# A kernel of two fp32 transformer blocks: products of the unscaled x in block 1, and the sums of squares around block 2's first MLP in another order

### What is the reference?

```python
h = rmsnorm(x, norm_mix_pre[l])          # x * rsqrt(mean(x^2) + eps) * gain
... = h @ w_in[l]                        # several branches, gates, attention
x = x + rmsnorm(merged @ w_out[l], norm_mix_post[l])
h = rmsnorm(x, norm_mem_pre[l])
mem_n = rmsnorm(mem, norm_memkv[l])
x = x + rmsnorm(memory_cross_attention(h, mem_n, w_mq[l], w_mkv[l], w_mo[l]), norm_mem_post[l])
h = rmsnorm(x, norm_ffn_pre[l])
u = h @ w_up[l]
ua, ub = u[..., :D_FF], u[..., D_FF:]
y = (jax.nn.silu(causal_dwconv(ua, conv_ffn_w[l])) * ub) @ w_down[l]
x = x + rmsnorm(y, norm_ffn_post[l])
```

### What does the change do?

In block 1 the products at the head of a stage take x times the gain, without the factor 1/rms, and the factor (one number for each token) is multiplied onto the result as it is taken from PSUM. Three units run side by side, block by block, as x arrives (`front_three`). The squares of x are kept in eight tiles and added by VectorE, followed by one matmul over the partitions. The mix stage does this for its first six units, and the later units use the normalised x; the memory query and the MLP use it throughout (the MLP's linear half carries it to the output of the down product). The first loads are reordered. The last hidden units no longer wait as one before the down product. In block 2, the addition of the context's squares moves from VectorE to GpSimd (`late_sum`), and the sums of x's squares stand amid the context's second parts. Below is the core of the diff, with the counterparts on ScalarE, bookkeeping and repetitions left out.

```diff
--- before.py
+++ after.py
+            def late_sum(n, full):
+
+                add = nc.gpsimd.tensor_tensor
+                pool.wait_ge(late_squared, 3 * n)
+                add(LATE_SQ[:, 0:2, :], LATE_SQ[:, 0:2, :], LATE_SQ[:, 2:4, :], ALU.add)
+                add(LATE_SQ[:, 4, :], LATE_SQ[:, 4, :], ACC[:, late(full)], ALU.add)
+                pool.drain()
+                add(LATE_SQ[:, 0, :], LATE_SQ[:, 0, :], LATE_SQ[:, 1, :], ALU.add)
+                pool.drain()
+                add(LATE_SQ[:, 0, :], LATE_SQ[:, 0, :], LATE_SQ[:, 4, :], ALU.add).then_inc(late_summed, 1)
+
...
+            def chunk_into(bk, hi, lo, wh, wl, ready=False):
+
+                for k in range(KB):
+                    if ready:
+                        m.add("lo")
+                        pe.wait_ge(lo_ready, m.at("lo"))
+                    w = slice(k * P, (k + 1) * P)
+                    nc.tensor.matmul(bank(bk), wh[:, w], hi[:, k, :], start=k == 0, stop=False)
+                    nc.tensor.matmul(bank(bk), wh[:, w], lo[:, k, :], start=False, stop=False)
+                    last = nc.tensor.matmul(bank(bk), wl[:, w], hi[:, k, :], start=False, stop=k == KB - 1)
+                unit_out(last)
...
+            def ring_chunk(bk, hi, lo, behind, ready=False):
+
+                slot = unit_in()
+                pe.wait_ge(taken[slot], m.at(f"use{slot}", 1 - behind))
+                m.add(f"use{slot}")
+                chunk_into(bk, hi, lo, WH[:, slot, :], WL[:, slot, :], ready)
...
+            def front_three(hi, lo, home):
+
+                assert m.n["units"] % SLOTS == 0
+                base = [m.at("units", x + 1) for x in range(3)]
+                homes = ((WH[:, 0, :], WL[:, 0, :]), (WH[:, 1, :], WL[:, 1, :]), (home[0][:], home[1][:]))
+                set_in(0)
+                set_in(1)
+                m.add("use0")
+                for k in range(KB + 2):
+                    if k < KB:
+                        m.add("lo")
+                        pe.wait_ge(lo_ready, m.at("lo"))
+                    for x in range(3):
+                        b = k - x
+                        if not 0 <= b < KB:
+                            continue
+                        if b == 0:
+                            pe.wait_ge(split_ready, base[x])
+                        w, o = slice(b * P, (b + 1) * P), bank(FRONT_BANKS[x])
+                        nc.tensor.matmul(o, homes[x][0][:, w], hi[:, b, :], start=b == 0, stop=False, skip_group_check=True)
+                        nc.tensor.matmul(o, homes[x][0][:, w], lo[:, b, :], start=False, stop=False, skip_group_check=True)
+                        last = nc.tensor.matmul(o, homes[x][1][:, w], hi[:, b, :], start=False, stop=b == KB - 1, skip_group_check=True)
+                        if b == KB - 1:
+                            unit_out(last)
+
+            def x_statistics():
+
+                m.add("xs")
+                pe.wait_ge(x_summed, m.at("xs"))
+                nc.tensor.matmul(bank(6), ONES[:], ACC[:, 0:T], start=True, stop=True).then_inc(stat_done, 1)
...
             pe.wait_ge(ones_in, 32)
-            sum_squares(T, 0)
-            pe.wait_ge(consts_in, 16 * 5)
+            for _ in range(24):
+                nc.tensor.matmul(bank(5, P), ONES[:], ONES[:], start=True, stop=True)
             for l in range(DEPTH):
 
-                chunk_pair(HHI, HLO, 1)
+                m.add("sq", KB)
+                if l:
+                    keep_clock(16)
+                front_three(FRONT_HI, FRONT_LO, THIRD_MIX)
+                x_statistics()
+                for u in range(3, FRONT):
+                    front_chunk(FRONT_BANKS[u], FRONT_HI, FRONT_LO)
                 if l == 0:
+                    pe.wait_ge(consts_in, 16 * 5)
                     memory_sums()
-                chunk_third(HHI, HLO, THIRD_MIX)
-                chunk(HHI, HLO)
-                with m.loop(pe, (C_V - 4) // 2, units=2, use0=1, use1=1):
+                for slot in range(SLOTS):
+                    ring_chunk(3 * slot, HHI, HLO, 2, slot == 0)
+                with m.loop(pe, (C_V - FRONT - 2) // 2, units=2, use0=1, use1=1):
                     chunk(HHI, HLO)
                     chunk(HHI, HLO)
 
...
                 chunk_pair(HHI, HLO)
+                x_statistics()
+                pe.wait_ge(split_ready, m.at("units", 1))
+                pe.wait_ge(vt_ready, m.at("vtr"))
+                m.add("use0")
+                chunk_into(1, HHI, HLO, THIRD_Q[0], THIRD_Q[1])
...
                 statistics(T)
-                sum_squares(T)
-
-                chunk_pair(HHI, HLO, 1)
-                chunk_third(HHI, HLO, THIRD_UP)
-                chunk(HHI, HLO)
-                with m.loop(pe, FF - 2, units=2, use0=1, use1=1):
-                    chunk(HHI, HLO)
-                    chunk(HHI, HLO)
-                m.add("lo", FF)
-                pe.wait_ge(lo_ready, m.at("lo"))
+                m.add("sq", KB)
+                keep_clock(16)
+                front_three(HHI, HLO, THIRD_UP)
+                x_statistics()
+                front_chunk(FRONT_BANKS[3], HHI, HLO)
+                with m.loop(pe, FF // 2 - 1, units=4, use0=2, use1=2):
+                    for bk in FRONT_BANKS[:4]:
+                        ring_chunk(bk, HHI, HLO, 1)
                 pe.sem_inc(passed, 1)
-                with m.loop(pe, KB // 2, units=2 * DOWN_UNITS, use0=1, use1=1):
+
+                def down(p, behind):
+
+                    pe.wait_ge(taken[p], m.at(f"use{p}", 1 - behind))
+                    m.add(f"use{p}")
+                    for k in range(FF):
+                        if k % KB == 0:
+                            slot = unit_in()
+                        if behind and p == 0:
+                            m.add("lo")
+                            pe.wait_ge(lo_ready, m.at("lo"))
+                        last = products(bank(3 * p), slot, k % KB, FHI[:, k, :], FLO[:, k, :], k == 0, k == FF - 1)
+                        if k % KB == KB - 1 or k == FF - 1:
+                            unit_out(last)
+
+                for p in range(2):
+                    down(p, 1)
+                with m.loop(pe, KB // 2 - 1, units=2 * DOWN_UNITS, use0=1, use1=1):
                     for p in range(2):
-                        set_in(p)
-                        for k in range(FF):
-                            if k % KB == 0:
-                                slot = unit_in()
-                            last = products(bank(3 * p), slot, k % KB, FHI[:, k, :], FLO[:, k, :], k == 0, k == FF - 1)
-                            if k % KB == KB - 1 or k == FF - 1:
-                                unit_out(last)
+                        down(p, 0)
+                m.add("sq", KB)
                 statistics(T)
-                if l < DEPTH - 1:
-                    sum_squares(T)
 
 
...
+            def spread(k, hi, gain):
+
+                m.add("x")
+                act.wait_ge(x_ready, m.at("x"))
+                A(hi[:, k, :], X[:, k, :], ACT.Identity, scale=gain).then_inc(hi_ready, 1)
+                x_square(k)
+
+            def x_square(k):
+                A(XSQ[:, k, :], X[:, k, :], ACT.Square, scale=D ** -0.5).then_inc(sq_ready, 1)
...
+            def spread_low(k, hi, lo, gain):
+
+                for b in (k, k + 1):
+                    m.add("hi")
+                    dve.wait_ge(hi_ready, m.at("hi"))
+                    STT(lo[:, b, :], X[:, b, :], gain(b), hi[:, b, :].bitcast(F32), ALU.mult, ALU.subtract).then_inc(lo_ready, 1)
+
+            def residual_spread(gain, hi, lo, next_gain, between=None):
+
+                for k in range(0, KB, 2):
+                    for b in (k, k + 1):
+                        STT(Y[:, b, :], Y[:, b, :], par(gain + b), RS[:, 0:T], ALU.mult, ALU.mult)
+                    dve.drain()
+                    for b in (k, k + 1):
+                        TT(X[:, b, :], X[:, b, :], Y[:, b, :], ALU.add).then_inc(x_ready, 1)
+                    if k:
+                        spread_low(k - 2, hi, lo, next_gain)
+                    if between is not None:
+                        between()
+                dve.drain()
+                spread_low(KB - 2, hi, lo, next_gain)
+
+            def x_squares_summed():
+
+                for k in (0, 4):
+                    m.add("sq", 4)
+                    dve.wait_ge(sq_ready, m.at("sq"))
+                    TT(XSQ[:, k:k + 2, :], XSQ[:, k:k + 2, :], XSQ[:, k + 2:k + 4, :], ALU.add)
+                dve.drain()
+                TT(XSQ[:, 0:2, :], XSQ[:, 0:2, :], XSQ[:, 4:6, :], ALU.add)
+                dve.drain()
+                TT(ACC[:, 0:T], XSQ[:, 0, :], XSQ[:, 1, :], ALU.add).then_inc(x_summed, 1)
...
+                def query(h):
+
+                    m.add("units")
+                    dve.wait_ge(units_done, m.at("units"))
+                    STT(QM[:, h, :], bank((0, 3, 1, 3)[h]), P ** -0.5, RS_Q[:], ALU.mult, ALU.mult).then_inc(taken[h % 2], 1)
...
```

(162 more changed lines are left out.)

206 lines of the change are left out of this document (114 added, 92 removed).

### What does the profiler show before the change?

The page is one execution under the profiler, slowest core; times in us unless marked ns, Lnnn a source line. Parts: engine busy times, 40 slices in busy tenths (PEclk is TensorE's granted clock), DMA queues, the critical chain, the costliest instruction groups (busy, mean ns, idle before and its releaser), DMA issues.

```text
span 3719.3 us, 51612 instructions
## 1 busy us (share of the span) xinstructions
PE 3563.9 (96%) x19116; PEld 2928.7 (79%) x19116; DVE 2009.1 (54%) x3303; ACT 1440.0 (39%) x2245; POOL 241.7 (6%) x384
## 2 busy tenths in 40 slices
PE   8999999999999999999999988999999998899998
PEld 6788877887787887688778776788888877678886
DVE  5634457777764445577784466543233544644445
ACT  3344354332324534533233356432122334743222
POOL 0000000001000000000000052000000002610000
PEclk9999999999999999999999999999999999999999
DMA  4222223446322233144551102111111121112222
GB/s 140 90 74 96 92 90 107 143 141 199 117 96 78 73 108 110 64 148 140 197 161 51 52 1 43 51 51 62 62 62 62 57 74 51 31 52 79 96 96 85
DMA packets 113077, 333.24 MB, mean 90 GB/s; under 512 B 32792, under 2 KB 33688, under 8 KB 112408
## 3 DMA queue, kind: packets, MB, share of 16 engines
q1 hardware_dynamic: 74112, 265.23, 21.4%
q0 software_dynamic: 14400, 52.44, 4.3%
q10 hardware_dynamic: 24408, 13.46, 1.7%
HBM read 328.99 MB, written 6.00 MB: 90 GB/s over the span
## 4 chain that ended last, share of the span: by engine, by line
PE 85%; DVE 6%; ACT 5%; issue 2%; DVEq 1%; POOL 0%; DMA 0%; ACTq 0%; POOLq 0%; SPq 0%
PE PS L671 14%; PE PS L673 14%; PE PS L672 14%; PE PS L1093 10%; PE PS L1094 10%; PE PS L1096 10%; PE PS L1350 1%; PE PS L758 1%; PE PS L1156 1%; PE PS L1158 1%; PE PS L1157 1%; PE PS L823 1%; DVE WL L2343 1%; ACT PB L2010 1%; ACT FULL_P L2010 1%
## 5 line engine op out<-in xcount | busy, mean ns | idle before, releaser
L2343 DVE TENSOR_TENSOR WL<-RAW,WH 128x1024 fp32r<-128x1024 f32 x476 | 582.4, 1224 | 556.4 <-ACT WH L1601 552.9
L1601 ACT ACTIVATE WH<-RAW 128x1024 fp32r<-128x1024 f32 x476 | 502.3, 1056 | 605.3 <-PE PS L1096 307.1
L671 PE MATMUL PS<-HHI,WH 128*128 128x512 f32 x1600 | 633.9, 396 | 7.4 <-DVE HLO L2380 5.3
L673 PE MATMUL PS<-HHI,WL 128*128 128x512 f32 x1600 | 628.2, 393 | 0.0
L672 PE MATMUL PS<-HLO,WH 128*128 128x512 f32 x1600 | 626.3, 391 | 0.0
L1093 PE MATMUL PS<-H2HI,WH 128*128 128x512 f32 (+1 forms) x1192 | 422.0, 354 | 6.1 <-DVE WL L2343 4.4
L1094 PE MATMUL PS<-H2LO,WH 128*128 128x512 f32 (+1 forms) x1192 | 401.5, 353 | 0.0
L671 PEld LDWEIGHTS PS<-HHI,WH 128*128 128x128 f32 x1600 | 300.6, 188 | 84.6 <-issue 11.0
L672 PEld LDWEIGHTS PS<-HLO,WH 128*128 128x128 f32 x1600 | 300.6, 188 | 65.6 <-issue 1.0
L673 PEld LDWEIGHTS PS<-HHI,WL 128*128 128x128 f32 x1600 | 300.6, 188 | 64.4
L1096 PE MATMUL PS<-H2HI,WL 128*128 128x512 f32 (+1 forms) x1192 | 349.1, 352 | 0.0
(11 more groups left out here) (425 smaller groups left out, 6021.6 us busy)
## 6 DMA issues: line engine op xcount, KB each, us to landing
RAW<-in_stream SPq DMA_DIRECT2D x494, 512.0 KB, 3.2
MODW<-in_modw POOLq DMA_DIRECT2D x96, 512.0 KB, 3.7
bias_rows<-in_rpb ACTq DMA_DIRECT2D x8, 476.2 KB, 6.7
X<-in_x SPq DMA_DIRECT2D x4, 512.0 KB, 5.5
MEM<-in_mem ACTq DMA_DIRECT2D x2, 1024.0 KB, 4.8
CROW<-in_crow POOLq DMA_DIRECT2D x4, 512.0 KB, 4.7
BIAS<-bias_rows ACTq DMA_DIRECT2D x8, 224.0 KB, 4.7
GRID<-bias_rows ACTq DMA_DIRECT2D x8, 224.0 KB, 4.6
```

What stands on the lines that cost most here:

```text
L671: nc.tensor.matmul(out, WH[:, slot, b * P:(b + 1) * P], hi, start=start, stop=False)
L673: return nc.tensor.matmul(out, WL[:, slot, b * P:(b + 1) * P], hi, start=False, stop=stop)
L1601: A(WH[:, d, :] if home is None else home[0][:], RAW[:, s, :], ACT.Copy).then_inc(high_split, 1)
L2343: TT(low_at, RAW[:, s, :], high_at.bitcast(F32), ALU.subtract).then_inc(split_ready, 1)
```

### How fast was the old version?

| | before |
|---|---|
| time, median of 3 (lowest to highest) | 3717.93 us (3715.01 to 3721.9) |
| the profiled execution's own time / its span | 3721.08 us / 3719.3 us |
| PE busy | 3563.9 us (96%) |
| DVE busy | 2009.1 us (54%) |
| ACT busy | 1440.0 us (39%) |
| POOL busy | 241.7 us (6%) |
| mean granted PE clock | 0.99 |
| share of PE in the chain that ended last | 85% |

### Faster or slower?

New time over old: 1.0114, so slower.

| | before | after |
|---|---|---|
| time, median of four runs (lowest to highest) | 3717.81 us (3715.01 to 3721.9) | 3760.35 us (3757.62 to 3764.19) |
| ratio, 95% interval | 1 | 1.0114 (1.0097 to 1.0132) |
| span of the profiled execution | 3719.3 us | 3762.4 us |
| PE busy | 3563.9 us | 3552.3 us |
| DVE busy | 2009.1 us | 2067.6 us |

What follows compares the result with a forecast made beforehand. TensorE was taken to bound the kernel, waiting at norms. Gains of 10 + 19 + 16 + 16 + 10 + 4 = 75 us, less 7 us for new waits, gave 3650 us, range 3634 to 3672.

Steps and rivals of the forecast that it cites:

- The step that failed: In the MLP's hidden units, VectorE's added work, about 1 us in each 11, was claimed to fit.
- 7 us taken back for all new waits: Across the kernel, 7 us were deducted from the summed gain for new waits for splits and bank releases.
- The norms: At the first layer's end and two MLP norms, products follow x block by block: 10 us, and 9.5 at each MLP norm.
- VectorE's part: At the first layer's end, residual and low part take three VectorE steps per block, some 17 us for 8 blocks.
- The trailing products: At the first layer's end, the trailing products of three units add 4 us after VectorE's blocks, ending near 995 us.
- The start: At the kernel's start, limited by loads, three units end near 23 us instead of 40: 16 us gained.
- The memory query: In each layer, the memory query loses its wait for statistics and the pacing behind it: 8 us gained.
- Down: At the MLP's down product, the 3.5 us wait and the lowered clock after it go: 5 us gained in each layer.
- Block 2: In block 2, the change gives perhaps 4 us.
- The other side: In 44 hidden units, VectorE releases banks and splits late, 2.5 us each, ending at 3755 us; slower by over 0.2%: 0.04.

### Why was the prediction wrong?

**The main cause.** The change was forecast to save 68 us (3650 us) and cost 42.5 (3760.4 us). It takes results from PSUM on VectorE and lets that engine run behind TensorE, and VectorE's program was not laid out for this. VectorE did its steps in the order of its program in all rows read here, and at two places a step that TensorE needs at once stands behind others or is missing. In the mix stage's pooling loop no weight unit is split (holes of 15.5 and 11.4 us, with the granted clock at 0.50 for the 5 us behind the first). In the hidden units a PSUM bank is released 5.8 us behind a unit's end, while TensorE's next unit takes 5.5 us; before, ScalarE took that bank after 0.6 us. With splits put into the pooling loop alone the kernel took 3734.7 us, with one modulation step put ahead of a split alone 3729.4, and with both and one split of the down product moved 3702.8, against 3760.4 changed and 3717.8 before. No work was taken away in these, so the order of these places cost some 57 us of the changed kernel, more than the 42.5 us by which it became slower.

**The step that failed** is "VectorE's added work in the hidden units, about 1 us in each 11, fits", with 7 us taken back for all new waits. The amount did fit: with the modulation step moved, TensorE is busy in 200.00 of 200 us while VectorE does 160.9 us of work, 11.7 more than before at the same pace, which is 0.6 in each 11. But I judged by the sum of busy times and not by the chain from a unit's end to the release of the bank, which was 5.8 us: the hidden units from the fourth unit on took 241.6 us in each layer, 226.0 with that step moved, and 229.3 before, which has the wait of 3.5 us ahead of the down product in it. I also didn't follow the count that places the splits through the pooling loop; the mix stage behind its seventh unit lost 18.4 and 13.1 us.

The gains were forecast too high as well. With the order mended the kernel took 3702.8 us, 15 below the one before and still 53 above the 3650 that were forecast. In that run the down product lost 5.9 and 13.8 us against before, where 5 each had been counted as gained; the rest is in the terms that follow.

**The norms** (10 us at the first layer's end and 9.5 at each of two MLP norms): the products did follow x block by block, and the gains were 9.7, 6.9 and 7.1 us. VectorE's part was right: 8 blocks took 16.3 us at both norms, where some 17 were forecast. The trailing products were mis-sized at 4 us. The three units ended 8.7 us behind the last low part at the first layer's end (1020.2 for 1011.5) and 9.5 us behind it at the first MLP norm (613.0 for 603.5). Their 72 matmuls take TensorE 16.5 us by themselves, the first could begin only 6.4 us after VectorE's first residual step, and the granted clock behind the 4.4 us of idle time ahead of it was 0.61 and 0.50 for the first 4.4 and 4.5 us, where it was 1.00 before. That the first gain came out near 10 is partly luck: VectorE began the residual 5.1 us after the last down product, 1.8 us sooner than before, which the forecast did not count.

**The start** (16 us): 8.9 at the seventh unit. The three units ended at 30.9 us and not near 23. They share one pace, so all three went on only when the low part of the third weight unit was there at 17.6 us, and what was left then took 13.3 us. Before, they had ended at 43.4 us and not at 40, as the memory's sums of squares stood among them; after the change these 3.3 us come behind the sixth unit.

**The memory query** (8 us in each layer): next to nothing. From the start of the last K and V product to the end of the memory stage it took 78.0 us for 76.8, and 76.3 for 77.0 in the second layer. In the six runs of the experiments, which leave this stage as it is in the changed kernel, it took 76.1 to 78.0 us, so a gain or loss of this size can't be read from one trace. The first query product did come sooner, 5.2 us behind the start of the last K and V product and not 9.9. But the attention behind it is a chain across three engines, and the factor for the queries must come first: the reciprocal root is ready only at 522.1 us. Of the 4.6 us gained 0.3 was left at the first product of the memory's output.

**Down** (5 us gained in each layer): 8.5 and 13.4 us lost. The wait of 3.5 us, which stands ahead of the down product, did go, and down begins while VectorE still has two hidden units to finish; the timeline has their last low part at 868.57 us, 12.7 us into the stage. VectorE is busy for 113.4 us of the 134.2, and was for 94.5 of 125.7 before, and TensorE waits for its splits: 5.05 us for one at 872.22. Moving one split ahead left the time at 3759.1 us, and moving two more at 3761.7; each time the wait went to a later split. So it isn't the place of one split. Whether it is the unfinished hidden units, or the modulation steps of 2.7 us that stand between the splits and that TensorE doesn't need there, stays open: no run moved either.

**Block 2** (4 us): its time from the first product on fell by 1.9 us (1769.6 to 1767.7). In the six runs of the experiments, which leave block 2 as it is in the changed kernel, it took 1762.9 to 1767.4 us, so against the one trace of the kernel before the gain is 1.9 to 6.7 us, and the forecast of 4 is not refuted. The four additions of the context's squares take 5.2 us on GpSimd, from 2453.64 to 2458.85 us, where VectorE took 2.0. Which part of the reordering brought the gain was not tried by itself.

**The other side** was named, with a time of 3755 us: VectorE, which takes results from PSUM, releases banks and splits late. I gave "slower" a chance of 0.04. The mechanism was the right one, though in the hidden units it cost far less than the 2.5 us for each that I set (241.6 us and 226.0 with the step moved is 0.7 for each of 22), and the rest came from two stages that I had not counted. That 3755 lies near the measured 3760 is luck.

The Trainium skill, page "Perfetto Trace Analysis", section "Tensor Engine Instruction", has VectorE, ScalarE and GpSimd as strictly first in, first out. The traces agree: VectorE idled 2.22 us for a weight's high part, while the 1.4 us modulation behind it was ready, as the gain from putting it ahead shows.

### What carries over to other kernels?

When work moves to an engine that also feeds the bottleneck, adding up busy time is not enough. Follow the chain from the event that the engine waits for to the next thing that it gives back, and compare it with the time that the bottleneck can go without. Where a count places steps in a program (a split when the target is behind), a change ahead of the loop alters the placing inside it: look at each long stretch of the feeding engine for the steps that the ring needs. And a wait that a moved step only hands to a later one says that the place of that one step was not the limit. Whether too much work stands behind it, or other steps that could wait, needs a run of its own.

### What did the runs show of the hardware?

A short wait costs TensorE more than its idle time in the profile. In the hidden units it is 8.6 us of idle time in 200 (191.41 busy), and 59 matmuls of 876 are missing, which at 0.228 us each are 13.5 us. The granted clock was 1.00 in both stretches.

In short stretches the granted clock was mostly 0.50 or 1.00, that is the levels of 1.2 and 2.4 GHz. After the hole of 15.5 us it was 0.50 from 79 to 84 us, with a matmul of 512 columns every 0.43 us (12 in 5 us), and 0.99 in the next 5 us (23). After the 5.05 us hole in the down product it was 0.60 for 4.8 us. The length of a hole alone does not tell the level behind it: in the kernel before, TensorE waited 3.5 us ahead of the down product in both layers, and the 5 us behind the wait ran at 0.50 in the first layer (12 matmuls) and at 1.00 in the second (22). The down product took 125.7 us there and 121.0 here, so a comparison of one stage in two traces can hold some 5 us that the change did not make.
